# A fifth weight slot for a streamed mixture of 32 experts, a written-out expert loop, and attention scores in row groups

**Profile.** How to read it: one execution, slowest core, us unless ns; L and a number is a source line. 1 busy time by engine, 2 the same in 40 slices (tenths; PEclk the granted TensorE clock), 3 DMA queues, 4 the chain that set the end, 5 groups by cost and what they waited for, 6 DMA issues and landing times.

```text
span 1073.1 us, 15435 instructions
## 1 busy us (share of the span) xinstructions
PE 951.2 (89%) x6032; PEld 671.7 (63%) x6032; DVE 487.5 (45%) x1053; ACT 223.9 (21%) x437; POOL 22.6 (2%) x34
## 2 busy tenths in 40 slices
PE   4798999999799988888689899999979998888878
PEld 3657888877755544444375788887866554444437
DVE  2667599798721111111029667989263111111102
ACT  2002132301412211212121212411032222121121
POOL 1000000000100000000000001000020000000000
PEclk9599999999699999999889998999979999999998
DMA  9999332579469999999943942442095999999951
GB/s 283 387 384 350 144 98 79 174 268 395 182 258 416 417 417 418 417 418 416 392 174 131 343 154 85 158 145 91 6 413 214 414 419 417 417 417 416 418 207 40
DMA packets 85808, 305.64 MB, mean 285 GB/s; under 512 B 4240, under 2 KB 6912, under 8 KB 69376
## 3 DMA queue, kind: packets, MB, share of 16 engines
q1 hardware_dynamic: 85344, 304.51, 72.4%
q0 software_dynamic: 416, 0.46, 0.6%
HBM read 303.90 MB, written 1.05 MB: 284 GB/s over the span
## 4 chain that ended last, share of the span: by engine, by line
PE 60%; DMA 23%; DVE 9%; issue 3%; ACT 3%; SPq 2%; DVEq 0%; ACTq 0%
DMA ring<-in_w_up 21%; PE ps L521 15%; PE ps L760 12%; PE ps L775 6%; PE ps L515 5%; PE ps L465 4%; DVE arena L1179 4%; PE ps L674 3%; PE ps L866 3%; PE ps L700 2%; PE ps L456 2%; DMA ring<-in_w_ada 2%; PE ps L568 2%; PE ps L745 1%; PE ps L558 1%
## 5 line engine op out<-in xcount | busy, mean ns | idle before, releaser
L760 PE MATMUL ps<-ring,arena 128*64 128x256 f32 x2048 | 235.2, 382 | 42.2 <-DMA ring<-in_w_up 39.7
L760 PEld LDWEIGHTS ps<-ring,arena 128*64 128x64 f32 x2048 | 145.1, 137 | 116.8 <-issue 55.5
L521 PE MATMUL ps<-hT,ring 128*128 128x256 f32 x768 | 168.1, 380 | 0.0
L521 PEld LDWEIGHTS ps<-hT,ring 128*128 128x128 f32 x768 | 146.4, 191 | 20.7 <-issue 1.0
L465 PEld LDWEIGHTS ps<-const,arena 128*128 128x128 f32 (+1 forms) x580 | 68.2, 151 | 111.2 <-issue 99.7
L465 PE MATMUL ps<-const,arena 128*128 128x128 f32 (+1 forms) x580 | 102.1, 303 | 31.9 <-issue 15.6
L1522 DVE COPY arena<-ps 128x256 f32<-128x256 f32 x64 | 27.2, 425 | 225.3 <-PE ps L760 225.3
L775 PE MATMUL ps<-ring,rstd 128*64 128x512 f32 x512 | 123.9, 605 | 0.0
L1063 ACT COPY arena<-ps 128x512 f32 x64 | 37.7, 589 | 316.8 <-PE ps L465 316.8
L1179 DVE SCALAR_TENSOR_TENSOR arena<-ring,silu_c,arena 128x512 f32<-128x512 f32 x132 | 99.2, 752 | 4.7
L1323 DVE SCALAR_TENSOR_TENSOR arena<-arena,taps 128x256 f32<-128x256 f32 x232 | 92.3, 481 | 0.0
(11 more groups left out here) (179 smaller groups left out, 801.6 us busy)
## 6 DMA issues: line engine op xcount, KB each, us to landing
ring<-in_w_gate SPq DMA_DIRECT2D x64, 1024.0 KB, 20.1
ring<-in_w_up SPq DMA_DIRECT2D x64, 1024.0 KB, 21.9
ring<-in_w_down SPq DMA_DIRECT2D x64, 1024.0 KB, 18.8
ring<-in_w_ada SPq DMA_DIRECT2D x24, 2048.0 KB, 13.9
ring<-in_w_in SPq DMA_DIRECT2D x14, 2048.0 KB, 17.5
ring<-in_w_out SPq DMA_DIRECT2D x4, 2048.0 KB, 7.9
ring<-in_w_attn_out SPq DMA_DIRECT2D x2, 2048.0 KB, 8.2
ring<-in_w_conv_out SPq DMA_DIRECT2D x2, 2048.0 KB, 8.5
```

The source lines that it names most:

```text
L521: last = mm(ps[:, bank + n // 2, (n % 2) * T:(n % 2 + 1) * T], wt[:, c, n * P:(n + 1) * P], hT[:, c, :], start=c == 0, stop=c == DC - 1)
L760: last = mm(ps[g * BLK:(g + 1) * BLK, 0, 0:FE], xe[:, buffer, c, :], gate_up_of(slot)[:, g, c, :], start=c == 0, stop=c == DC - 1)
```

**Timings so far.**

| | us |
|---|---|
| median of 3 runs | 1069.88 (1068.22 to 1071.38) |
| the profiled execution | 1074.86, its span 1073.1 |
| TensorE matmul busy | 951.2 (89% of the span) |
| TensorE weight load busy | 671.7 (63%) |
| VectorE / ScalarE / GpSimd busy | 487.5 / 223.9 / 22.6 |
| read from HBM | 303.90 MB, mean 285 GB/s read and written |

**Computes.**

```python
N_HEADS, HEAD_DIM, IDX_HEADS, IDX_DIM = 8, 64, 8, 32
N_EXPERTS, TOP_K_INNER, D_EXPERT = 32, 2, 256
...
rel = jax.nn.relu(jnp.einsum("bqhd,bsd->bqhs", iq_blk, ik).astype(jnp.float32))
score = jnp.einsum("bqhs,bqh->bqs", rel, iw_blk.astype(jnp.float32)) * INDEX_SCALE
...
s = jnp.einsum("bqhd,bqkd->bqhk", q_blk, k_g).astype(jnp.float32) * scale
...
for e in range(N_EXPERTS):
    hid = jax.nn.silu(t @ w_gate[e]) * (t @ w_up[e])
    y = y + combine[:, e:e + 1] * (hid @ w_down[e])
```

**Change tried.** The ring and the arena of temporary buffers become one tensor. The mixer's gates and the two convolution buffers, which are dead once the branches are merged, now lie right behind the ring, and a fifth expert slot lies over them. Expert 0 is loaded there as soon as the merge is done; experts 1 to 4 go to the four slots in the ring. The buffers of the expert stage are laid out anew to make room: the gathered inputs and the combine weights go into hT, so VectorE makes the combine weights only after hT has been transposed. Layer 1's mixer items start at the third region of the ring. The expert loops of SyncE, TensorE, ScalarE and VectorE, four experts to a turn before, are written out for all 32. The score products contract over the 32 or 64 rows of their own head; the zeroed copies of the keys are gone, and so are the copies and the clearing that made them.

```diff
-NEXP = 4
+NEXP = 5
 RING = NITEM * ITEM
-assert RING == NEXP * EXP
+assert RING == (NEXP - 1) * EXP
+FIRST_REGION = (0, 2)
+
+
+def region_of(layer, i):
+
+    return (i + FIRST_REGION[layer]) % NITEM
+
+
+def slot_of(e):
+
+    return (e + NEXP - 1) % NEXP
+
+
+def slots_under(region):
+
+    return [s for s in range(NEXP) if s * EXP < (region + 1) * ITEM and (s + 1) * EXP > region * ITEM]
...
-                            ("qr", TC * (HEADS + 2) * HD), ("ir", TC * (IH + 4) * ID), ("turned", 9 * T),
-                            ("scores", HEADS * T), ("probsT", HEADS * T), ("gates", 2 * DC * T),
-                            ("ca", CC * T), ("cb", CC * T), ("pad", CC * (T + TAPS - 1)),
+        end_mix = lay(MIX, (("gates", 2 * DC * T), ("ca", CC * T), ("cb", CC * T), ("kvi", TC * N_KVI), ("qk", TC * (HEADS + 1) * HD), ("tmp", TC * (HEADS + 1) * HD),
+                            ("qr", TC * (HEADS + 2) * HD), ("ir", TC * (IH + 4) * ID), ("turned", 8 * T),
+                            ("scores", HEADS * T), ("probsT", HEADS * T), ("pad", CC * (T + TAPS - 1)),
                             ("drop", TC * T), ("stat", 160)))
-        end_ex = lay(EX, (("hn", TC * D), ("onehot", TC * PAIRS), ("weighted", TC * PAIRS), ("spread", 4 * T),
-                          ("sorted", DC * PADDED), ("made", DC * PADDED), ("xe", 2 * DC * BLK),
-                          ("gate_up", FE), ("y", D // 2), ("route", 520)))
-        arena_at = next_address()
-        arena = sb("arena", [P, max(end_mix, end_ex)])
+        end_ex = lay(EX, (("sorted", DC * PADDED), ("made", DC * PADDED), ("spread", 4 * T), ("onehot", TC * PAIRS),
+                          ("gate_up", FE), ("y", D // 2), ("route", 520)), at=EXP)
+        space_at = next_address()
+        space = sb("space", [P, RING + max(end_mix, end_ex)])
+        ring, arena, arena_at = space[:, 0:RING], space[:, RING:], space_at + 4 * RING
...
-        IQT, QT, KT = 0, 4, (3, 8)
+        IQT, IKT, KT, QT = 0, 2, 3, 4
...
-        index_kt = probsT[:, 0:4, :]
...
-        hn = ex("hn").rearrange("p (t d) -> p t d", t=TC)
+        hn = ex("made")[:, TC * D:2 * TC * D].rearrange("p (t d) -> p t d", t=TC)
+        hT_flat = hT[:, :, :].rearrange("p c t -> p (c t)")
+        assert hT_flat.shape[1] == 2 * DC * BLK + TC * PAIRS
         onehot = ex("onehot").rearrange("p (t s) -> p t s", t=TC)
-        weighted = ex("weighted").rearrange("p (t s) -> p t s", t=TC)
+        weighted = hT_flat[:, 2 * DC * BLK:].rearrange("p (t s) -> p t s", t=TC)
...
+        xe = hT_flat[:, 0:2 * DC * BLK].rearrange("p (b c s) -> p b c s", b=2, c=DC)
...
-        def item_slot(i):
-            return ring[:, (i % NITEM) * ITEM:(i % NITEM + 1) * ITEM]
+        def item_slot(layer, i):
+
+            region = region_of(layer, i)
+            return ring[:, region * ITEM:(region + 1) * ITEM]
 
         def gate_up_of(slot):
 
-            return ring[:, slot * EXP:slot * EXP + 4096].rearrange("p (g c n) -> p g c n", g=2, c=DC)
+            return space[:, slot * EXP:slot * EXP + 4096].rearrange("p (g c n) -> p g c n", g=2, c=DC)
 
         def expert_down(slot):
-            return ring[:, slot * EXP + 4096:slot * EXP + 6144].rearrange("p (f n) -> p f n", f=FC)
+            return space[:, slot * EXP + 4096:slot * EXP + 6144].rearrange("p (f n) -> p f n", f=FC)
...
+                        over = slots_under(region_of(l, i))
+                        sp.wait_ge(*sig[l - 1].expert_used.at(max(e for e in range(NE) if slot_of(e) in over) + 1))
+                    dst = item_slot(l, i)
...
+                for e in range(NE):
+                    slot = slot_of(e)
 
                     def src(name, pattern, **kw):
-                        return w[name][l, bass.ds(e, 1)].rearrange(pattern, **kw)
-                    if nth is not None:
-                        sp.wait_ge(*s.gate_up_used.at(nth))
+                        return w[name][l, e].rearrange(pattern, **kw)
+
+                    if e >= NEXP:
+                        sp.wait_ge(*s.gate_up_used.at(e - NEXP + 1))
+                    elif slot == NEXP - 1:
+                        sp.wait_ge(*s.merged_ready.at(4))
+                    else:
+                        wait_used([i for i in range(len(items) - NITEM, len(items))
+                                   if slot in slots_under(region_of(l, i))])
                     sp.dma_start(gate_up_of(slot)[:, 0].rearrange("p c n -> p (c n)"),
-                                 src("w_gate", "a (p c) n -> p (a c n)", c=DC)).then_inc(gate_up_in[l][slot], 16)
+                                 src("w_gate", "(p c) n -> p (c n)", c=DC)).then_inc(gate_up_in[l][slot], 16)
                     sp.dma_start(gate_up_of(slot)[:, 1].rearrange("p c n -> p (c n)"),
-                                 src("w_up", "a (p c) n -> p (a c n)", c=DC)).then_inc(gate_up_in[l][slot], 16)
-                    if nth is not None:
-                        sp.wait_ge(*s.expert_used.at(nth))
-                    sp.dma_start(expert_down(slot),
-                                 src("w_down", "a (f p) n -> p (a f) n", p=P)).then_inc(down_in[l][slot], 16)
-
-                for slot in range(NEXP):
-
-                    wait_used([i for i in range(len(items) - NITEM, len(items))
-                               if (i % NITEM) * ITEM < (slot + 1) * EXP and (i % NITEM + 1) * ITEM > slot * EXP])
-                    load_expert(slot, slot)
-                with sp.Fori(1, NE // NEXP) as r:
-                    for slot in range(NEXP):
-                        load_expert(slot, r * NEXP + slot, (r - 1) * NEXP + slot + 1)
+                                 src("w_up", "(p c) n -> p (c n)", c=DC)).then_inc(gate_up_in[l][slot], 16)
+                    if e >= NEXP:
+                        sp.wait_ge(*s.expert_used.at(e - NEXP + 1))
+                    sp.dma_start(expert_down(slot), src("w_down", "(f p) n -> p f n", p=P)).then_inc(down_in[l][slot], 16)
...
                     for h in range(IH):
+                        rows = slice(ID * (h % 4), ID * (h % 4 + 1))
                         last = mm(ps[:, 4 + h % 4, (h // 4) * n:(h // 4 + 1) * n],
-                                  turned[:, IQT + h // 4, t * P:(t + 1) * P], index_kt[:, h % 4, 0:n],
+                                  turned[rows, IQT + h // 4, t * P:(t + 1) * P], turned[rows, IKT, 0:n],
                                   start=True, stop=True)
...
                     for h in (range(HEADS) if t == 0 else range(4 * half, 4 * half + 4)):
                         at = h // 2 if t == 0 else h // 2 % 2
+                        rows = slice(HD * (h % 2), HD * (h % 2 + 1))
                         last = mm(ps[:, 4 + h % 2, at * n:(at + 1) * n],
-                                  turned[:, QT + h // 2, t * P:(t + 1) * P], turned[:, KT[h % 2], 0:n],
+                                  turned[rows, QT + h // 2, t * P:(t + 1) * P], turned[rows, KT, 0:n],
                                   start=True, stop=True)
...
-                    def step_up(e, r, j):
-
-                        pe.wait_ge(gate_up_in[l][j], r * 32 + 32)
+                    for e in range(NE):
+                        pe.wait_ge(gate_up_in[l][slot_of(e)], 32 * (e // NEXP + 1))
                         pe.wait_ge(*s.xe_ready.at(e + 1))
-                        gate_up(j, j % 2).then_inc(s.gate_up_used.sem, 1)
-
...
+                        gate_up(slot_of(e), e % 2).then_inc(s.gate_up_used.sem, 1)
+                        if e >= 2:
+                            pe.wait_ge(*s.y_kept.at(e - 1))
+                            if e >= 3:
+                                pe.wait_ge(*s.y_stored.at(e - 2))
+                            turn_y().then_inc(s.y_turned.sem, 1)
+                        if e >= 1:
+                            pe.wait_ge(down_in[l][slot_of(e - 1)], 16 * ((e - 1) // NEXP + 1))
+                            pe.wait_ge(*s.hid_ready.at(e))
+                            down(slot_of(e - 1)).then_inc(s.expert_used.sem, 1)
...
-                    with pe.Fori(1, NE // NEXP) as r:
-                        for j in range(NEXP):
-                            step_up(r * NEXP + j, r, j)
-                            step_turn_y(r * NEXP + j - 2)
-                            step_down(r * NEXP + j - 1, r - (j == 0), (j - 1) % NEXP)
-                            step_turn_gate_up(r * NEXP + j)
-                    step_turn_y(NE - 2)
-                    step_down(NE - 1, NE // NEXP - 1, NEXP - 1)
-                    step_turn_y(NE - 1)
+                    pe.wait_ge(*s.y_kept.at(NE - 1))
+                    pe.wait_ge(*s.y_stored.at(NE - 2))
+                    turn_y().then_inc(s.y_turned.sem, 1)
...
-                pool.memset(turned[:, KT[0], :], 0.0)
-                pool.memset(turned[:, KT[1], :], 0.0)
-                pool.memset(index_kt, 0.0)
...
-                    if g == 1:
-                        act.wait_ge(*s.pad_zero.at(1))
-                        for q in range(4):
```

(132 more changed lines are left out.)

1 line of the change is left out of this document (removed).

**Outcome.** Change in run time: -2.6%.

The changed kernel takes 1041.6 us (median of 4, 1041.21 to 1042.44) against 1069.12 us before: ratio 0.9739, 95% interval 0.9725 to 0.9753. The two profiled spans are 1073.1 and 1040.0 us and differ by 33 us, because the profiled execution of the kernel before was one of its longer ones; stretches taken from the two traces therefore add up to more than the medians differ.

A forecast was written before the change was run, and what follows sets the result against it. The prediction took the weight stream to bound the expert stage. It summed 1069.9 - 15.1 (fifth slot) - 4 (scores and copies) + 1 (written-out code) = 1051.8 us, and predicted 1052 us, range 1046 to 1060.

The forecast's parts named there:

- That term: Score products and key copies, both layers: 4 us saved in all, after the convolution on DVE absorbs part.
- The weight stream bounds the expert stage, and a fifth slot takes one expert's load out of each: Expert stage: DMA full at 417 GB/s; one more load in idle time saves nearly 7.5 us a layer, 15.1 us.
- PE did not become the bound: Expert stage: PE needs 6.6 us per expert, so 31 end near 505 us, just before the weights.
- The scores give perhaps 3 us a layer by overlap: Indexer and attention scores: if products of different row groups overlap, perhaps 3 us a layer saved.
- counted as 1 us a layer: Key copies in the mixer: four of 1.49 us become part of one, saving 1 us or more a layer.
- The convolution on VectorE absorbs part of it: Ahead of the output projection: the convolution on DVE ends the wait and absorbs part, leaving 4 us for both layers.
- Written-out code costs 1 us: Expert loops: written-out code must be fetched beside a full stream, 1 us lost.
- The rival of the prediction: Expert loops: fetch stalls exceed PE's spare 0.94 us per expert, 32 us against 19, ending near 1083 us; slower 0.04.

**Why the prediction was wrong.**

**The measured outcome.** Of the 27.5 us that the change took away, the fifth slot gives 15.05 us (the kernel with four slots took 1056.65 us against 1041.6), the score part 16.3 us when it is made alone on the kernel before (1053.07 against 1069.33 us), and the written-out loops with the new layout cost 3.6 us (1056.65 against 1053.07). These are three steps of one way from the kernel before to the changed one, so they add up to the whole (27.8 us) whatever their causes. On the other way the slot and the loops come first and give 7.5 us (1061.87 against 1069.33 us, with the padded keys kept), and the score part gives 20.3. The 4 us between the two ways are not explained; the intervals of the runs are about 3 us to each side. On both ways the main cause of the time below the range is the score part: 16 to 20 us, for which 4 us had been counted. That term was made of 6 us of overlap, 2 us of copies and 4 us that VectorE would absorb; in its place the runs give 8.3 us, 8.0 us and nothing absorbed.

**The weight stream bounds the expert stage, and a fifth slot takes one expert's load out of each.** Right in mechanism and size: 3.146 MB at 417 GB/s is 7.54 us, or 15.1 us for two layers, and the run with four slots gave 15.05. From the first to the last gate and up product the stage took 222.2 and 222.5 us with four slots and 214.6 us in both layers with five (221.6 and 220.7 us in the kernel before). PE did not become the bound; in 880 to 990 us it was busy 97.38 of 110 us beside a full stream.

**The scores give perhaps 3 us a layer by overlap.** Mis-sized, in two ways. The prediction took one group of products and guessed at the overlap. The timelines of layer 0 have five groups, the kernel before first and the changed one second (start, length, operation):

```profile
93.31 3.68 PE L558 MATMUL ps<-arena 128*128 128x128 f32 x16 [2.57 <-ACT arena L983]
...
110.64 3.62 PE L558 MATMUL ps<-arena 128*128 128x256 f32 x16
...
129.96 2.96 PE L568 MATMUL ps<-arena 128*128 128x128 f32 x16
134.32 3.66 PE L568 MATMUL ps<-arena 128*128 128x256 f32 x8 [1.39 <-DVE arena L1306]
```

```profile
89.66 0.73 PE L572 MATMUL ps<-space 32*128 32x128 f32 x16 [0.81 <-ACT space L972]
...
104.33 1.15 PE L572 MATMUL ps<-space 32*128 32x256 f32 x16
...
121.38 1.16 PE L583 MATMUL ps<-space 64*128 64x128 f32 x16
123.94 1.14 PE L583 MATMUL ps<-space 64*128 64x256 f32 x8 [1.40 <-DVE space L1289]
```

The fifth, attention's second half, goes from 1.73 us on the chain of waits, or 1.89 us in layer 1's timeline, to 1.14. These four alone fall from 13.9 to 4.2 us. At full clock the 256-column group shows the size best: 3.62 to 1.15 us with four row groups, 1.89 to 1.14 us with two. The Trainium skill (TensorE: Matmul & The Clock Gate, Measured speedup vs the span model) gives 3.07 times for four row groups of 32 rows and 512 columns. Here, with 256 columns, 3.62 over 1.15 is 3.1, so the trace agrees. That it is overlap and not narrowness is shown by the run in which only the order of the heads was changed: eight records in the lower rows ahead of eight in the upper took 1.71 us instead of 1.16.

Overlap alone is still only half of it. With row groups but with the padded copies kept, the kernel took 1062.58 us, 8.3 us less than before, and not 16.3 (the intervals are 6 to 12 us and 14 to 20 us). The other 8 us come with the copies, counted as 1 us a layer. Themselves they are 1.76 us a layer: the wait of TensorE ahead of the first scores was 2.57 us with them and 0.81 us without.

The rest goes with TensorE's clock; this is read from the traces, and no run isolates it. In the 5 us from the start of the first score products the granted clock was 0.66 in both layers of the kernel before, and 0.50 and 0.66 with row groups and the copies kept: the level falls from 2.4 to 1.2 GHz for part of that time. Behind the wait of 0.81 us it was 1.00 in both layers of the changed kernel, and so in every layer of the four other kernels without the copies. With the copies kept and short products, the low clock fell on the next projection block, which took 16.5 us in layer 0 and 15.7 in layer 1 for 14.0. In the kernel before it lay on the score products as well, which is why they read 3.68 us. The fall isn't certain, though: in layer 0 of the kernel with the fifth slot and the padded keys TensorE waited 2.57 us too, and the clock stayed at full speed, with 2.05 us for the same 16 products.

```profile
90.31 2.05 PE L572 MATMUL ps<-space 128*128 128x128 f32 x16 [2.57 <-ACT space L982]
```

```profile
90.31:95.31 5.00, 5.00 (x31) 4.64 (x32) 1.69 (x5) 2.31 (x2) 0.00 (x0) 1.00 1.04 385
```

So five of six waits of 2.57 us had a fall behind them, and none of ten waits of 0.81 us. Over the stretch from the second block to the softmax's output the mean clock of layer 0 was 0.95 before, 0.93 with row groups and the copies kept, and 1.00 after. How much of the 8 us the clock makes up in a usual execution is open, since the traces of those two kernels with copies are of executions 5 to 6 us above their medians. A second fall, at attention's products, stands in the trace of every kernel in one layer or both (in the changed one in layer 1, whose mean clock over that stretch was 0.96); its cause wasn't isolated.

**The convolution on VectorE absorbs part of it.** Wrong: nothing was absorbed. The work on the chain ahead of the output projection isn't the convolution. It is the gating of the two branches, with two blocks of modulation products between, and VectorE starts it when TensorE's last products of the attention branch are done. VectorE's timeline in layer 1, the kernel before first and the changed one second:

```profile
730.28 0.69 DVE L1389 TENSOR_TENSOR arena<-ps,arena 128x512 f32<-128x512 f32 x1 [1.59 <-PE ps L674]
```

```profile
702.13 0.69 DVE L1372 TENSOR_TENSOR space<-ps,space 128x512 f32<-128x512 f32 x1 [1.59 <-PE ps L689]
```

Its length is fixed, but it moved with TensorE: from the end of those products to the output projection's first group that waits for the last merged part it was 18.63 us before (730.26 to 748.89 us) and 18.64 us after (702.10 to 720.74 us).

**Written-out code costs 1 us.** Too small: 3.6 us, the new layout included. Two kernels with four slots and short score products show where, the rolled one first and the written-out one second. From the last expert's gate and up products to the products behind the exit from the branch it was 29.1 and 29.8 us in layer 0, and 21.4 and 25.0 in layer 1. The gate and up products took 220.8 and 222.2 us, and 220.8 and 222.5, so some 3 us lie inside the stream; whether those are fetches isn't shown. These four rises add up to 7.4 us and not to 3.6, in part since the written-out kernel's trace is of its longest execution, 2.5 us above its median. The rival of the prediction, stalls inside the written-out loop that would cost 32 us, did not occur.

The pauses at the exit come from the branch that TensorE passes over. With the never-taken other branch of TensorE in the changed kernel cut to a single wait and nothing else changed, both pauses at each exit (6.24 and 5.01 us, 3.56 and 1.73 us) vanished and the kernel took 1023.16 us, 18.4 us less. The Trainium skill (Runtime: NRT & Kernel Launch, Instruction fetch mechanics) says that a taken branch to a target outside the small fetched window stalls until the page has come. The vanished pauses agree with it. The kernel before, whose exits took 28.0 and 21.5 us against 17.6 with the short branch, was probably paying for its own other branch as well; that it would gain from the cut wasn't run.

**What to carry to other kernels.**

Products that contract over 32 or 64 rows should read just those rows, in row groups, with neighbours in different groups: a zero-padded copy costs the overlap, and the pause in which TensorE waits for the copies, behind which the clock fell in five cases of six. Before a saving on one engine is written off as absorbed by another, look at what starts the other engine's work: here it was the very engine that had been made faster. And look at the pauses called issue behind a conditional: cutting the branch that never runs to one wait was worth 18 us.

**What the runs showed of the hardware beyond that.**

TensorE starts products of different row groups within hundredths of a microsecond of each other: this answer for a window of 0.04 us of the changed kernel has four.

```profile
605.28 0.50 PE L572 MATMUL ps<-space 32*128 32x256 f32 x4
```

It does so out of the order of the program as long as a row group's run is short: with four records of one group in a row the groups took 1.17 and 1.14 us, as with two, and only with eight in a row did the time grow, from 1.16 to 1.71 us.

The pauses at the exit of the changed kernel were 6.24 and 5.01 us in layer 0, where the weight stream was full (DMA share 1.04 over 507 to 524 us), and 3.56 and 1.73 us in layer 1, where the queues were nearly idle (0.01 over 1007 to 1021 us). Whether the stream is what doubles them wasn't tested. The first pause was as long in the kernel before (6.22 us), whose other branch is rolled, so it didn't grow with the length passed over; only with that branch down to one wait was it gone. How short the branch must be wasn't tried.
